# Two transformer blocks: the second block's feed-forward products by seven block products in place of eight

## What was changed

Both products of the feed-forward part are split into 2 x 2 blocks and worked by the Winograd form of Strassen's scheme: seven block products, with sums of the operands before them and of the results behind them.

- Up: the blocks are two tiles of tokens, two halves of the 1024 inputs, and the up and the gate columns of a group as the two column blocks. The result is token major: a tile of tokens is stationary, and the group's 512 (in the last group 256) weight columns stream past it, four products for each of the seven. TensorE transposes the hidden values (`turn_hidden`), ScalarE copies them to HFF.
- Down: the blocks are two tiles of tokens, even and odd tiles of hidden columns, and two output halves. The weights are loaded by rows (512 rows of 1024), in the order `DOWN_ORDER`, and all seven results are gathered in seven PSUM banks at once.
- VectorE makes all the sums: four of weights for each up group and each down chunk, four of x, four of hidden values for each group, and those of the results.

```diff
+        DOWN_ORDER = [0, 1, 5, 2, 3, 4]
...
@@ tensor engine @@
-                for n in FF_TILES:
-                    w = next_slot_2()
-                    for j in range(0, n, 2):
-                        u = bank_for()
...
-                            for c in range(2):
-                                last = product(U(u)[:, c * SEQ:(c + 1) * SEQ], lambda k: w[:, k, (j + c) * P:(j + c + 1) * P],
-                                               lambda k: XT2[:, k, :], KT)
...
-                            last = product(U(us[t])[:, :], lambda k: HFF[:, 8 * i + k, t * P:(t + 1) * P],
-                                           lambda k: w[:, k, :], k1 - 8 * i, start=(i == 0), stop=(i == 2))
...
+                def up_part(n, lhs, rhs, lets_go=False):
+
+                    u = bank_for()
+                    for k in range(4):
+                        last = mm(U(u)[:, 0:n], lhs(k), rhs[:, k, 0:n], start=(k == 0), stop=(k == 3))
+                        if k == 0 and (lets_go or held[0]):
+                            release(last)
+                    last.then_inc(full[u % BANKS], 1)
...
+                for i, n in enumerate(FF_WIDTHS):
+                    wu, wg = slot[arrives(l, ("up", i))], slot[arrives(l, ("gate", i))]
+                    if i == 0:
+                        evacuated(xt)
+                    up_part(n, x_tile(0, 0), wg[:, 0:4, :])
+                    up_part(n, x_tile(1, 0), wg[:, 4:8, :])
+                    if i == 0:
+                        normed_tile(1)
+                    else:
+                        for t in range(2):
+                            turn_hidden(i - 1, [t])
+                    nc.tensor.wait_ge(sem["w_sums"], pe.due("w_sums", 3))
...
+                    up_part(n, x_sum(1), wu[:, 0:4, :])
...
+                    up_part(n, x_tile(0, 1), up_sum(0, n))
...
+                    up_part(n, x_sum(0), up_sum(1, n))
...
+                    up_part(n, x_sum(2), wu[:, 4:8, :])
+                    nc.tensor.wait_ge(sem["w_sums"], pe.due("w_sums"))
+                    up_part(n, x_tile(1, 1), wg[:, 4:8, :], lets_go=True)
...
+                for places in ((0,), (1,), (2,), (3,), (4, 5)):
...
+                    down_part("p1", h_tile(0, 1), weights(0, 0), places)
+                    down_part("p2", h_tile(1, 1), weights(1, 0), places)
+                    if places[0] == 0:
+                        turn_hidden(5, [0, 1])
+                    nc.tensor.wait_ge(sem["w_sums"], pe.due("w_sums", 4 * len(places) - 1))
+                    down_part("p7", h_sum(1), weights(0, 1), places)
+                    down_part("p5", h_tile(0, 0), sums(0), places)
+                    down_part("p6", h_sum(0), sums(1), places)
+                    nc.tensor.wait_ge(sem["w_sums"], pe.due("w_sums"))
+                    down_part("p4", h_tile(1, 0), sums(2), places)
...
+                    down_part("p3", h_sum(2), weights(1, 1), places)
...
@@ vector engine @@
+                    if which == 0:
+                        step(tt(up_sum(0, n), wu[:, 0:4, :], wg[:, 0:4, :], ALU.subtract), "w_sums")
+                    elif which == 1:
+                        step(tt(up_sum(1, n), wu[:, 4:8, :], up_sum(0, n), ALU.subtract), "w_sums")
+                    elif which == 2:
+                        step(tt(wu[:, 0:4, :], wu[:, 4:8, :], wu[:, 0:4, :], ALU.subtract), "w_sums")
+                    else:
+                        step(tt(wg[:, 4:8, :], wg[:, 4:8, :], up_sum(1, n), ALU.subtract), "w_sums")
...
+                    landed(u_p2)
+                    nc.vector.wait_ge(free[u_p1 % BANKS], dv.uses(u_p1))
+                    frees(tt(part[0], part[1], U(u_p2)[:, 0:n], ALU.add), u_p2)
+                    up_sums(i, 3)
+                    if i:
+                        hidden_sums(i - 1, turned)
+                    u_p7, u_p5, u_p6, u_p3, u_p4 = [dv.unit() for _ in range(5)]
+                    landed(u_p5)
+                    if i + 1 < len(FF_WIDTHS):
+                        up_sums(i + 1, 0)
+                    else:
+                        down_sums(0)
+                    landed(u_p6)
+                    frees(tt(part[1], part[1], U(u_p6)[:, 0:n], ALU.add), u_p6)
+                    step(tt(part[2], part[1], U(u_p5)[:, 0:n], ALU.add))
...
+                    if i + 1 < len(FF_WIDTHS):
+                        up_sums(i + 1, 1)
+                    else:
+                        down_sums(1)
+                    landed(u_p3)
+                    frees(tt(part[2], part[2], U(u_p3)[:, 0:n], ALU.add), u_p3)
+                    nc.vector.wait_ge(sem["gate_silu"], dv.due("gate_silu"))
+                    step(tt(part[0], part[0], part[2], ALU.mult), "hid_ready")
+                    if i + 1 < len(FF_WIDTHS):
+                        up_sums(i + 1, 2)
+                    landed(u_p4)
+                    frees(tt(part[1], part[1], U(u_p4)[:, 0:n], ALU.add), u_p4)
...
+                hidden_sums(5, [turned])
+                for place in range(2, 6):
+                    down_sums(place)
...
+                landed(u_p4)
+                frees(tt(x(0, 0), x(0, 0), U(u_p4)[:, :], ALU.add), u_p4)
+                layer_norm(False, 0, 0)
+                step(tt(x(1, 1), x(1, 1), with_p6, ALU.add))
+                landed(u_p3)
+                frees(tt(x(1, 1), x(1, 1), U(u_p3)[:, :], ALU.add), u_p3)
+                layer_norm(False, 1, 1)
```

More of the change, by code:

```diff
@@ L361, in build, with up_sum, down_sum, quarter @@
         assert base2 + 19464 <= ARENA
+        XSUM = up(2048, 1536).rearrange("p (i k n) -> p i k n", i=3, k=4)
+        HSUM = up(9728, 4224).rearrange("p (i j n) -> p i j n", i=3, j=FT // 2)
+        PARTS = [[SCR2[:, CN * b:CN * (b + 1)] for b in range(4)], [up(13952 + CN * b, CN) for b in range(4)]]
+        WSUM = [X1[:, 4096:6144], X1[:, 6144:8192]]
+        DSUM = [(up(16000, 1024), up(17024, 1024), X1[:, 5120:6144]),
+                (X1[:, 4096:5120], X1[:, 6144:7168], X1[:, 7168:8192])]
+        def up_sum(i, n):
+            return WSUM[i][:, 0:4 * n].rearrange("p (k n) -> p k n", k=4)
+        def down_sum(place, i, pairs):
+            return DSUM[place % 2][i][:, 0:CN * pairs].rearrange("p (j n) -> p j n", j=pairs)
+        def quarter(s, pairs, row, col):
+            return wide[s][:, 0:2 * pairs, :].rearrange("p (j h) n -> p j h n", h=2)[:, :, row, col * CN:(col + 1) * CN]
+        def hidden(i, n, row, t):
+            return HFF[:, 4 * i:4 * i + n // P, t * P:(t + 1) * P].rearrange("p (j h) n -> p j h n", h=2)[:, :, row, :]
         class Delta:
@@ L394, in build @@
         FF_TILES = [4, 4, 4, 4, 4, 2]
+        FF_WIDTHS = [P * n for n in FF_TILES]
+        DOWN_ORDER = [0, 1, 5, 2, 3, 4]
+        arrived = {}
         def turn_pairs(src, pairs=range(4), lane=ALL):
@@ L620, in load_2, with load_rows_2 @@
                 eng.dma_start(slot[s][:, 0:kt, 0:n], src.rearrange("(k p) n -> p k n", p=P)).then_inc(sem[f"chunk{s}"], 16)
+            def load_rows_2(src, kt):
+                q = count[0]
+                count[0] += 1
+                s = SLOTS_2[q % RING_2]
+                nc.sync.wait_ge(sem["chunk_used"], loaded + q - RING_2 + 1)
+                eng.dma_start(wide[s][:, 0:kt, :], src.rearrange("(k p) n -> p k n", p=P)).then_inc(sem[f"chunk{s}"], 16)
             for l in range(DEPTH):
@@ L634, in _ @@
                         load_2(A[name][l, :, c * CN:(c + 1) * CN])
-                for i, n in enumerate(FF_TILES):
-                    for half in range(2):
+                for i, n in enumerate(FF_WIDTHS):
+                    for half in (1, 0):
                         at = half * D_FF + i * CN
-                        load_2(A["w_ffn_up_2"][l, :, at:at + n * P], n=n * P)
-                for c in range(2):
-                    for i in range(3):
-                        k1 = min(FT, 8 * i + 8)
-                        load_2(A["w_ffn_down_2"][l, 8 * i * P:k1 * P, c * CN:(c + 1) * CN], kt=k1 - 8 * i)
+                        load_2(A["w_ffn_up_2"][l, :, at:at + n], n=n)
+                for i in DOWN_ORDER:
+                    load_rows_2(A["w_ffn_down_2"][l, i * CN:i * CN + FF_WIDTHS[i], :], FF_TILES[i])
             sp.due("ln_ready", 16 * DEPTH // 2 - 4)
@@ L807, in next_slot_2, with arrives @@
             return slot[s]
+        def arrives(l, what):
+            q = chunks_2[0]
+            s = SLOTS_2[q % RING_2]
+            chunks_2[0] += 1
+            landed_at = pe.due(f"chunk{s}", 16)
+            nc.tensor.wait_ge(sem[f"chunk{s}"], landed_at)
+            arrived[l, what] = (s, landed_at, LAYER_USES * DEPTH + q + 1)
+            return s
         def release(ins):
@@ L1536, in _ @@
                 by_tokens(HAT, pairs=yt, before_last=lambda: xt.extend(normed_tile(0)))
-                for n in FF_TILES:
-                    w = next_slot_2()
-                    for j in range(0, n, 2):
-                        u = bank_for()
[L1541 to L1549, removed]
```

(178 more changed lines are left out.)

22 lines of the change are left out of this document (13 added, 9 removed).

## The program it belongs to

```python
x = _layernorm(DEEPNORM_ALPHA * x + mix, ln1_g, ln1_b)

gu = jnp.einsum('bsd,df->bsf', x, w_ffn_up)
gt, up = jnp.split(gu, [D_FF], axis=-1)
ffn = jnp.einsum('bsf,fd->bsd', jax.nn.silu(gt) * up, w_ffn_down)
x = _layernorm(DEEPNORM_ALPHA * x + ffn, ln2_g, ln2_b)
```

## Where the time went without the edit

| | before |
|---|---|
| median of 3 runs | 3049.51 us (3049.34 to 3056.68) |
| span of the profiled execution | 3056.3 us (the run of 3056.68 us is the one next to it) |
| PE busy | 2825.9 us, 92% |
| DVE busy | 941.1 us, 31% |
| ACT busy | 568.6 us, 19% |
| 2131 to 2287 us (up product, first layer) | PE 152.90, DVE 11.89, ACT 10.12 us; granted clock 1.00; 145 GB/s |
| 2287 to 2363 us (down product, first layer) | PE 75.80, DVE 7.49, ACT 0.20 us; granted clock 1.00; 159 GB/s |
| 2820 to 2979 us (end of the mixer and up product, second layer) | PE 157.87, DVE 8.25, ACT 9.66 us; granted clock 0.99 |

### One profiled run, no edit

The page is one execution under the profiler, slowest core; times in us unless marked ns, Lnnn a source line. Parts: engine busy times, 40 slices in busy tenths (PEclk is TensorE's granted clock), DMA queues, the critical chain, the costliest instruction groups (busy, mean ns, idle before and its releaser), DMA issues.

```text
span 3056.3 us, 32161 instructions
## 1 busy us (share of the span) xinstructions
PE 2825.9 (92%) x13172; PEld 1685.8 (55%) x13172; DVE 941.1 (31%) x1904; ACT 568.6 (19%) x1121; POOL 74.7 (2%) x125
## 2 busy tenths in 40 slices
PE   6998889999989998978787999999999999999998
PEld 3455554434335555423332786664884786665883
DVE  2545532222325453111111334343001434342001
ACT  1143211111101241111100213420000213420000
POOL 2100000000001000000000000001000000000000
PEclk8999889999999998887877999999999999999999
DMA  9324249999997347999999433225344432234341
GB/s 282 95 81 154 83 174 390 409 409 409 409 407 238 124 145 286 408 409 409 409 409 403 146 138 107 87 83 167 138 143 152 153 128 99 83 100 149 138 155 65
DMA packets 237440, 670.26 MB, mean 219 GB/s; under 512 B 8112, under 2 KB 18664, under 8 KB 237296
## 3 DMA queue, kind: packets, MB, share of 16 engines
q1 hardware_dynamic: 230480, 653.28, 56.8%
q0 software_dynamic: 6816, 14.94, 2.1%
HBM read 667.09 MB, written 2.90 MB: 219 GB/s over the span
## 4 chain that ended last, share of the span: by engine, by line
PE 69%; DMA 20%; DVE 5%; SPq 2%; ACT 2%; issue 1%; POOL 0%; DVEq 0%; ACTq 0%; POOLq 0%
PE bank L857 32%; DMA ring<-in_exp_w_up_dram 19%; PE bank L1438 8%; PE bank L869 8%; PE bank L1456 4%; PE bank L313 3%; PE bank L1078 3%; SPq L559 2%; PE bank L1130 1%; PE bank L1017 1%; PE bank L1278 1%; PE bank L899 1%; PE bank L1039 1%; PE bank L1117 1%; PE bank L825 1%
## 5 line engine op out<-in xcount | busy, mean ns | idle before, releaser
L869 PE MATMUL bank<-ring,arena 128*64 128x512 f32 (+1 forms) x2992 | 603.0, 649 | 122.7 <-DMA ring<-in_exp_w_up_dram 90.6
L857 PE MATMUL bank<-arena,ring 128*128 128x256 f32 (+1 forms) x2496 | 530.7, 374 | 0.6 <-ACT arena L415 0.6
L857 PEld LDWEIGHTS bank<-arena,ring 128*128 128x128 f32 x2496 | 463.8, 190 | 67.9 <-issue 1.8
L857 PE MATMUL bank<-ring,arena 128*128 128x512 f32 (+1 forms) x1116 | 468.5, 580 | 4.4 <-DVE arena L2870 1.7
L869 PEld LDWEIGHTS bank<-ring,arena 128*64 128x64 f32 (+1 forms) x2992 | 175.3, 129 | 528.7 <-issue 421.5
L857 PEld LDWEIGHTS bank<-ring,arena 128*128 128x128 f32 x1116 | 210.8, 190 | 251.9 <-issue 247.5
L1438 PE MATMUL bank<-ring,arena 128*128 128x512 f32 x640 | 296.0, 593 | 0.0
L2539 DVE COPY arena<-bank 128x512 f32<-128x512 f32 x64 | 44.3, 692 | 412.0 <-PE bank L869 411.2
L1438 PEld LDWEIGHTS bank<-ring,arena 128*128 128x128 f32 x640 | 111.7, 191 | 91.8 <-issue 91.8
L1456 PEld LDWEIGHTS bank<-ring 128*128 128x128 f32 x928 | 118.8, 192 | 42.0 <-issue 37.3
L1278 PEld LDWEIGHTS bank<-arena 128*128 128x128 f32 x1024 | 121.3, 198 | 34.1 <-issue 34.1
(11 more groups left out here) (294 smaller groups left out, 2363.7 us busy)
## 6 DMA issues: line engine op xcount, KB each, us to landing
ring<-in_exp_w_down_dram SPq DMA_DIRECT2D x64, 2048.0 KB, 20.6
ring<-in_exp_w_up_dram SPq DMA_DIRECT2D x63, 2048.0 KB, 23.9
ring<-in_exp_w_gate_dram SPq DMA_DIRECT2D x60, 2048.0 KB, 23.6
ring<-in_w_in_dram SPq DMA_DIRECT2D x42, 2048.0 KB, 7.7
ring<-in_ada_w_dram SPq DMA_DIRECT2D x24, 2048.0 KB, 11.5
ring<-in_w_ffn_up_dram SPq DMA_DIRECT2D x20, 2048.0 KB, 7.9
ring<-in_w_out_dram SPq DMA_DIRECT2D x8, 2048.0 KB, 9.6
ring<-in_w_ffn_down_dram SPq DMA_DIRECT2D x8, 2048.0 KB, 7.8
```

Source lines behind the costliest of these rows:

```text
L857: last = mm(o, lhs(k), rhs(k), start=start and k == 0, stop=stop and k == kt - 1)
L869: last = mm(U(us[c])[g * rows:(g + 1) * rows, :], lhs(k), rhs(i, c), start=(k < parts), stop=(k >= KT - parts))
```

## Forecast, written ahead of the run

TensorE was taken to bound the second block's feed-forward part. Per layer, 24.6 us less work, minus 5 for late last columns and 2.4 at the end, gives 17 us, twice 34: 3016 us, range 3005 to 3033.

## On the chip

Run time went down by 1.2%.

| | before | after |
|---|---|---|
| median | 3053.1 us (4 runs, 3049.34 to 3057.41) | 3017.24 us (4 runs, 3014.2 to 3017.46) |
| ratio | | 0.9882, 95% interval 0.9863 to 0.9900 |
| span of the profiled execution | 3056.3 us | 3015.0 us (its own time 3017.21 us) |
| start of the second block (transpose of its first rows) | 1680.18 us | 1673.34 us |
| second block, from there to the end | 1376.1 us | 1341.7 us |

The time fell by 36 us. Of the 41.3 us between the two spans, 6.8 us lie in the first block, which the change doesn't touch and whose length, 1668.8 to 1680.2 us in the six traces kept, varies from one execution to the next. The second block is 34.5 us shorter.

The account below looks back on a forecast made before the run.

Parts of the forecast that it names:

- TensorE's work, 24.6 us less a layer: Second block's feed-forward: up products fall from 152.8 to 132.7 us, down from 75.8 to 66.3; with 5 us transposes, 24.6 less.
- VectorE's sums stay hidden: Full up group of 512 hidden columns: VectorE's sums take some 17 us against 25 us of TensorE, so they stay hidden.
- The last hidden columns come 5 us late: At the half group TensorE has 13 us, VectorE that group's work and two 4.9 us down sums; transposes wait about 5 us.
- The end of a layer, 2.4 us more: Layer end: the last bank's additions stand behind a later first normalisation, costing 2.4 us more per layer.
- The wait for the second half of the input shrinks: Input of the feed-forward part: the 1.97 us wait shrinks, but sums of x take its place; no net size given.
- The way to the other side: Up groups: three weight sums (6.9 us) end after products wanting them; 38 us a layer, about 3076 us; chance of slower 0.05.

## Review

### Why the prediction came out so close, and where it had luck

The forecast was 3016 us; the kernel took 3017.24 us, against 3053.1 before (ratio 0.9882, interval 0.9863 to 0.9900). The main cause of the gain is what was named: TensorE bounds the feed-forward part and was given an eighth less product work. Its parts, one by one:

- **TensorE's work, 24.6 us less a layer, 5 us of new transposes already counted.** Confirmed. By their starts the up products take 132.4 us (forecast 132.7), the down products 66.1 us where nothing waits (66.3), and the 44 transposes 4.8 us at the full clock; all told the work fell by some 25 us a layer. With one of the seven up products made twice, the kernel took 3057.22 us, and its second block 37.3 us more, which is the full price of 5.5 products of 3.44 us in two layers. So one block product of the up part, saved or not, decides whether the kernel gains at all. A small part of the saving is not the eighth product: 256 columns took 0.434 us before, 512 columns take 0.859 us, which over the 352 old up products is an estimate of 1.6 us a layer for the wider streams. The forecast had both rates, and so had this in its sum.
- **VectorE's sums stay hidden, some 17 us a group against 25 of TensorE.** Confirmed. VectorE's work in the up product rose from 12 to 97 us, and TensorE's group repeats every 24.9 us. With the weight sums cut to 8 columns, the up products took the same 121.3 us, and only the wait ahead of the last transposes, the next item, went away. The sum of 2048 elements takes 2.29 us, as extended from shorter ones. The Trainium skill ("VectorE: DVE Perf Modes", section "The TRN2 errata — SBUF-src ops pay a fixed extra latency per instruction") gives (N + 151)/0.96 ns for a float32 `tensor_tensor`, 691 and 2291 ns for 512 and 2048; the trace agrees with 692 and 2292.
- **The last hidden columns come 5 us late.** The wait was 5.81 us in each layer, and it is VectorE's order: the 4.9 us of the second down chunk's sums stood ahead of the last two multiplications. With these sums moved behind them the wait was 0.78 us. What the forecast did not have is the clock: behind each such wait the granted clock was at 0.50, the level of 1.2 GHz, and a few matmuls ran at half speed. By the starts, that is 1.4 us in the first layer and 2.7 in the second. So this term was 10 us for the two layers in the forecast, and 15.7 us in fact: 11.6 us of waiting and 4.1 us of slow clock. Moving the sums gave 14.1 us of it back in the traces.
- **The end of a layer, 2.4 us more.** At the kernel's end it was 2.6 us (10.8 against 8.2 us from the last product to the end). Between the layers, the next one's first transposes waited 2.25 us in place of 0.34, and the first 16 records behind them took 8.37 us in place of 7.10; these transposes start 0.1 us behind VectorE's last step of the first tokens' layer norm. Next to the kernel that has the up product by seven and the down product as before, the stretch from there to the second layer's last `w_out` product is 3.1 us longer. The forecast gave no working for its 2.4 us; it was right in kind, and short by 0.2 and 0.7 us.
- **The wait for the second half of the input shrinks, and sums of x take its place.** Confirmed. 2.26 us became 1.89 us, and TensorE's longest wait there, 1.63 us, ends 0.1 us behind the first sum of x.

Over the two layers, these costs were some 6.6 us larger than forecast: 5.7 us at the last hidden columns, and 0.9 us at the ends of the layers. The sum still fits, 34.5 us by the traces against 34, because about as much came in on the other side. The wait of 0.84 us ahead of the down product, which the forecast did not count as saved, went away twice, 1.7 us. Some 3 us are a wait and a slow clock (granted 0.91 at the second layer's up product) that only the trace of before holds. The rest, about 2 us, is in TensorE's work and in the wait for the input. So the mechanism and its large terms were right, but that the sum is met within 1 us is luck: misses of 6 to 7 us cancelled. It is luck for the total too, as the runs of the kernel before alone spread from 3045.57 to 3059.36 us.

What the forecast did not say, and the traces do: the gain is all in the up half. With the up product by seven and the down product as before, the kernel took 3014.36 us, and its second block was 3.0 us shorter than with the whole change. The down half saves 11 products of 0.86 us in a layer, 18.9 us in two, and pays 11.6 us in two waits of 5.8, 4.1 us in the slow clock behind them, and 5.7 us in later layer norms, 21.4 us in all. That is a loss of 2.5 us, of the 3.0 us measured. It rests on one trace of each: the medians, 3017.24 and 3014.36 us, have intervals that overlap, and the slow clock alone cost 1.4 us in one layer and 2.7 us in the other. It earns only with its sums in another place: with the second chunk's sums behind the last hidden values, the whole kernel took 3008.88 us, and its second block was 11.1 us shorter than with the up half alone (5.5 us by the medians).

The way to the other side, weight sums that end after the products that want them, did not happen: in every full group they were ready. TensorE's groups follow each other every 24.91 us without a wait for them; VectorE makes the sums of the next group while TensorE is still in the one before.

The down half alone was not run; its share is taken as the difference between the whole change and the up half alone.

### What to carry to other kernels

In this kernel the scheme with fewer products paid where TensorE was the bound and VectorE nearly idle, at the full price of the products saved. To judge such a change, compare the two engines' times group by group, not over the stage. The group that counts is the one that breaks the pattern, here the half-size group at the seam between the two products, where VectorE had the work of two stages and TensorE the shortest time. Where an engine with a fixed order prepares work for later and also closes a chain that TensorE waits on, put the chain first: by the traces that one move was worth 14 us here (8 us by the medians), and turned the down half of the scheme from a loss of some 3 us into a gain of 11.

### What the runs showed of the hardware

A wait of TensorE can cost more than its length. The granted clock behind the waits, in the kernel of the change (first two rows: behind the 5.8 us wait of the first and of the second layer; third: behind the 2.25 us wait):

```profile
2272.00:2273.80 1.80, 1.80 (x6) 1.28 (x7) 0.00 (x0) 0.61 (x2) 0.00 (x0) 0.50 0.12 39
...
2938.00:2942.50 4.50, 4.31 (x8) 2.25 (x9) 1.30 (x5) 2.07 (x3) 0.00 (x0) 0.50 0.02 4
...
2340.00:2345.00 5.00, 4.95 (x10) 2.12 (x9) 4.39 (x8) 1.06 (x3) 0.00 (x0) 0.70 0.82 278
```

And with the sums moved, behind a wait of 0.78 us in each layer:

```profile
2273.00:2278.00 5.00, 4.91 (x15) 2.52 (x16) 4.86 (x5) 2.07 (x3) 0.00 (x0) 1.00 0.87 341
2932.90:2938.00 5.10, 5.05 (x15) 2.59 (x16) 4.93 (x5) 2.07 (x3) 0.00 (x0) 1.00 0.79 319
```

After 5.8 us of idling TensorE was at the lower level, 1.2 GHz, each time, and came back to 2.4 GHz with the work that followed, sooner in one layer than in the other though the programs are the same. After 0.78 us the clock stayed at 1.00. In between it went either way: after the wait of 1.97 us in the kernel before, the clock was 1.00 in the first layer's up product, and 0.91 over the first 20 us of the second layer's, which took 151.07 us in place of 149.44. The Trainium skill ("TensorE: Matmul & The Clock Gate", "What's actually happening") describes the clock as gated by how busy the engine has been; the rows agree.

A float32 product of 512 columns stands in the trace as two records and took 0.86 us, one of 256 columns 0.43 us, with 128 x 128 weights loaded for each record. That is 1.68 us per 1000 columns at 512 wide, and 1.69 us at 256 wide in the up product before, so the wider streams by themselves gained about 1%. A float32 transpose of 128 x 128 is one record and took 0.11 us.
